# Half of the 1024-point token transform from cosine and sine sums, the other half from their difference, in a two-layer backbone on eight cores

### What does this kernel compute?

```python
def _fourier(u):
    B, T, _ = u.shape
    ug = u.reshape(B, T, F_GROUPS, F_GROUP_CH).astype(jnp.float32)
    y = jnp.fft.fft2(ug, axes=(1, 3), norm='ortho').real
    return y.reshape(B, T, F_WIDTH).astype(u.dtype)
```

### What does the change do?

The latent transform multiplies by the cosine and sine tables of the first 512 frequencies alone and keeps the two sums apart: their sum is frequency f, their difference frequency 1024 - f, written backwards. Frequency 512 comes from a sum with alternating signs ("ny"). Each layer so has 4 "d1k" groups of 8 matmuls and two table loads, where it had 8 and four. The second half's places (units 42 to 48) are gone; the "ada" slabs, the gate pieces from 4 on, and ScalarE's two functions for the gates move to other units.

```diff
 FILL_A = [(n, "u", n) for n in range(6)] + [
 ...
-    (22, "d1k", 0), (23, "d1k", 1), (25, "d1k", 2), (26, "d1k", 3), (28, "ada", 5)]
+    (22, "d1k", 0), (24, "d1k", 1), (27, "d1k", 2), (29, "d1k", 3), (30, "ny", 0), (33, "ada", 5)]
 FILL_Z = [(51, "tr", 2), (52, "tr", 3)]
 FILL_E = [(NU, "tr", 4), (NU, "tr", 5)]
-FILL = [FILL_A + [(32, "ada", 6), (44, "d1k", 4), (45, "d1k", 5), (47, "d1k", 6), (48, "d1k", 7)] + FILL_Z
-        + [(56, "ada", 7), (62, "ada", 8), (68, "ada", 9), (75, "ada", 10)] + FILL_E,
-        FILL_A + [(42, "d1k", 4), (43, "d1k", 5), (45, "d1k", 6), (46, "d1k", 7)] + FILL_Z
-        + [(55, "ada", 6), (62, "ada", 7), (70, "ada", 8)] + FILL_E]
+FILL = [FILL_A + [(37, "ada", 6), (42, "ada", 7)] + FILL_Z + [(57, "ada", 8), (66, "ada", 9), (74, "ada", 10)] + FILL_E,
+        FILL_A + FILL_Z + [(57, "ada", 6), (66, "ada", 7), (74, "ada", 8)] + FILL_E]
 ...
-GATE_AT = {10 * (n // 4) + 9 + 2 * (n % 4): n for n in range(18)}
+GATE_AT = {u: n for n, u in enumerate((9, 11, 13, 15, 23, 25, 29, 31, 33, 35, 39, 41, 43, 45, 50, 53, 56, 59))}
 ...
-ALOADS = [[("ada", l, 4), ("dft", l, 0, 0), ("dft", l, 0, 1), ("ada", l, 5)] + [("ada", l, 6)] * (l == 0)
-          + [("dft", l, 1, 0), ("dft", l, 1, 1)] + [("ada", l, s) for s in ((7, 8, 9, 10), (6, 7, 8))[l]] for l in range(DEPTH)]
+ALOADS = [[("ada", l, 4), ("dft", l, 1), ("dft", l, 0), ("ada", l, 5)] + [("ada", l, 6)] * (l == 0)
+          + [("ada", l, s) for s in ((7, 8, 9, 10), (6, 7, 8))[l]] for l in range(DEPTH)]
 ...
-            self.pool_dft(pool, l, 0)
+            self.pool_dft(pool, l)
             self.pool_ada(pool, l, 5)
             if l == 0:
                 self.pool_ada(pool, l, 6)
             self.pool_gates(pool, l, 1)
-            self.pool_dft(pool, l, 1)
             for n in ((7, 8) if l == 0 else (6,)):
                 self.pool_ada(pool, l, n)
             self.pool_gates(pool, l, 2)
 ...
             elif kind == "d1k":
-                pc, c, cs = n // 4, n // 2 % 2, n % 2
+
+                c, cs = n // 2, 1 - n % 2
                 if n == 0:
                     emptied("ab", 11)
                 if c == 0:
-                    self.pe_weight(pe, ("dft", l, pc, cs))
+                    self.pe_weight(pe, ("dft", l, cs))
                 for tc in range(8):
                     mm = pe.matmul(bk[:], lhsT=self.ABt[4 + tc][:, c * 256 + cs * 128:c * 256 + cs * 128 + 128],
-                                   rhs=self.w_view(("dft", l, pc, cs), 512)[:, tc, :], start=(n % 2 == 0 and tc == 0),
-                                   stop=(cs == 1 and tc == 7))
-                if cs == 0:
-                    return
+                                   rhs=self.w_view(("dft", l, cs), 512)[:, tc, :], start=(tc == 0), stop=(tc == 7))
+            elif kind == "ny":
+                for c in range(2):
+                    for tc in range(8):
+                        mm = pe.matmul(bk[:, 2 * c:2 * c + 2], lhsT=self.ABt[4 + tc][:, c * 256:c * 256 + 128],
+                                       rhs=self.bd[:, 256:258], start=(tc == 0), stop=(tc == 7))
 ...
-            if u == 17:
+            if u == 20:
 
                 act.wait_ge(self.g_ab, l + 1)
 ...
             elif kind == "ab":
-                if n == 11:
-
-                    dve.wait_ge(self.x_ps, FILLS[l]["d256", 0][1])
+                if n >= 8:
+
+                    dve.wait_ge(self.x_ps, FILLS[l]["d256", n // 2 - 4][1])
 ...
             elif kind == "d1k":
-                s0 = 512 + n // 4 * 512
-                out, src = self.foT[:, n // 2 % 2, s0:s0 + 512], bk[:]
+
+                c = n // 2
+                if n % 2 == 0:
+                    if c == 1:
+                        dve.wait_ge(self.x_ev, FILLS[l]["d1k", 1][1])
+                    dve.tensor_copy(out=self.fsin[:], in_=bk[:]).then_inc(self.x_ev, 1)
+                    return
+                dve.wait_ge(self.x_ev, v - 1)
+                dve.tensor_tensor(out=self.foT[:, c, 512:1024], in0=bk[:], in1=self.fsin[:], op=ALU.add)
+                dve.tensor_tensor(out=self.foT[:, c, 1535:1024:-1], in0=bk[:, 1:512], in1=self.fsin[:, 1:512],
+                                  op=ALU.subtract).then_inc(self.x_ev, 1)
+                return
+            elif kind == "ny":
+                out, src = self.foT[:, :, 1024], bk[:, 0:4:2]
 ...
-                c_dft1k=dft(1024), c_dft256=dft(256))
+                c_dft1k=np.ascontiguousarray(dft(1024)[:, :, 0:512]), c_dft256=dft(256))
```

More of the change, by code:

```diff
@@ L91, in _fills @@
         for _, kind, n in FILL[l]:
-            if kind == "d1k" and n % 2 == 0:
-                table[kind, n] = (g, None)
-                continue
             if kind == "ada":
@@ L117 @@
 FILLS = _fills()
-GROUPS = [[k for k in FILLS[l] if FILLS[l][k][1] is not None] for l in range(DEPTH)]
+GROUPS = [list(FILLS[l]) for l in range(DEPTH)]
 ADA_IDX = {(l, s): 12 * l + s for l in range(DEPTH) for s in range(12)}
@@ L222, in declare_io @@
         self.c_sel = self.din("c_sel", [128, 2, 8, 128])
-        self.c_bd = self.din("c_bd", [128, 256])
-        self.c_dft1k = self.din("c_dft1k", [2, 1024, 1024])
+        self.c_bd = self.din("c_bd", [128, 258])
+        self.c_dft1k = self.din("c_dft1k", [2, 1024, 512])
         self.c_dft256 = self.din("c_dft256", [2, 256, 256])
@@ L241, in memory @@
         self.sel = sb(st, "sel", [128, 2, 8, 128], BF16)
-        self.bd = sb(st, "bd", [128, 256], BF16)
+        self.bd = sb(st, "bd", [128, 258], BF16)
         self.dft256 = sb(st, "dft256", [128, 2, 2, 256], BF16)
@@ L341, in mem_mixers @@
         self.foT = sb(ph, "foT", [128, 2, T], BF16)
-        self.ABt += [sb(ph, "ABt%d" % t, [128, 512], BF16) for t in range(7, 11)]
-        self.ABt.append(self.ABt[0])
+        self.ABt.append(sb(ph, "ABt7", [128, 512], BF16))
+        self.fsin = sb(ph, "fsin", [128, 512], F32)
+        self.ABt += self.ABt[0:4]
     def semaphores(self, st):
@@ L437, in w_used @@
         if w[0] == "dft":
-            return self.x_ps, FILLS[l]["d1k", 4 * w[2] + 3][1]
+            return self.x_ps, FILLS[l]["d1k", 3][1]
         if w[0] in ("wpa", "wpmf"):
@@ L604, in pool_program, with pool_dft @@
                                    landed, 16)
-    def pool_dft(self, pool, l, pc):
-        for cs in range(2):
-            self.pool_square(pool, ("dft", l, pc, cs), self.c_dft1k[cs][:, pc * 512:(pc + 1) * 512], 512)
+    def pool_dft(self, pool, l):
+        for cs in (1, 0):
+            self.pool_square(pool, ("dft", l, cs), self.c_dft1k[cs], 512)
     def pool_om(self, pool, l):
@@ L929, in fill @@
             bk = banks[6 + g % 2]
-            if g >= 2 and not (kind == "d1k" and n % 2 == 1):
+            if g >= 2:
                 emptied(*GROUPS[l][g - 2])
@@ L1730, in dve_attention @@
             for at, kind, n in FILL[l]:
-                if at == u and (kind, n % 2) != ("d1k", 0):
+                if at == u:
                     taken(kind, n)
@@ L2014, in _consts @@
     ang = 2.0 * np.pi * np.outer(c, c) / 64.0
-    bd = np.zeros((128, 256), np.float64)
+    bd = np.zeros((128, 258), np.float64)
     for g in range(2):
@@ L2018, in _consts @@
         bd[g * 64:(g + 1) * 64, 128 + g * 64:128 + (g + 1) * 64] = np.sin(ang) / 8.0
+    bd[:, 256:258] = np.where(np.arange(128) % 2 == 0, 1.0, -1.0)[:, None] / 32.0
     def dft(n):
```

### Where does the old version spend its time?

The page is one execution under the profiler, slowest core; times in us unless marked ns, Lnnn a source line. Parts: engine busy times, 40 slices in busy tenths (PEclk is TensorE's granted clock), DMA queues, the critical chain, the costliest instruction groups (busy, mean ns, idle before and its releaser), DMA issues.

```text
span 1989.2 us, 29648 instructions; the slowest of 8 cores (1978.4 to 1989.2 us)
## 1 busy us (share of the span) xinstructions
PE 1721.9 (87%) x10840; PEld 853.0 (43%) x10840; DVE 788.6 (40%) x1177; ACT 689.7 (35%) x1034; POOL 363.0 (18%) x415
## 2 busy tenths in 40 slices
PE   5377487779999999999978848687899999999999
PEld 4143243554444444444434314355344444444454
DVE  1526574264444511211126657417444552121111
ACT  3633466632222711111135345573222262111111
POOL 2008302261111010000001830207111100100000
PEclk8589688879999999999989969778899999999999
DMA  9920429677654235334563041664663433342562
GB/s 217 213 58 2 64 44 124 93 95 159 75 47 55 33 43 64 43 35 43 61 110 114 3 64 23 91 91 66 152 82 32 50 52 43 50 57 30 65 92 59
DMA packets 230268, 143.80 MB, mean 72 GB/s; under 512 B 103536, under 2 KB 214000, under 8 KB 230128
## 3 DMA queue, kind: packets, MB, share of 16 engines
q0 software_dynamic: 194160, 99.53, 41.9%
q1 hardware_dynamic: 35968, 42.38, 7.0%
HBM read 219.91 MB, written 21.50 MB: 121 GB/s over the span
## 4 chain that ended last, share of the span: by engine, by line
PE 74%; DVE 9%; ACT 5%; issue 5%; DMA 4%; POOL 1%; another core or an unknown queue 1%; DVEq 0%; ACTq 0%; POOLq 0%
PE bank L1228 23%; PE bank L1167 13%; PE bank L1244 11%; PE bank L1176 4%; PE bank L1197 4%; DMA adab_u<-w_ada 2%; PE bank L916 2%; PE bank L902 2%; DMA wb_u<-c_dft1k 2%; DVE cvb_u L1674 1%; PE bank L809 1%; PE bank L964 1%; PE bank L811 1%; PE bank L1127 1%; PE bank L937 1%
## 5 line engine op out<-in xcount | busy, mean ns | idle before, releaser
L1228 PE MATMUL bank<-hT_u,wb_u 128*128 128x512 bf16 x2112 | 456.2, 379 | 0.0
L1228 PEld LDWEIGHTS bank<-hT_u,wb_u 128*128 128x128 bf16 x2112 | 206.3, 98 | 249.4 <-issue 0.7
L1167 PE MATMUL bank<-hT_u,wb_u 128*128 128x512 bf16 x1152 | 262.0, 385 | 4.1 <-DVEq L1537 4.1
L1244 PE MATMUL bank<-hid_u,wb_u 128*128 128x512 bf16 x1056 | 235.4, 379 | 0.0
L1989 DVE TENSOR_TENSOR hid_u<-bank,fsl_u 128x512 bf16<-128x512 f32 x132 | 90.9, 691 | 348.5 <-ACT fsl_u L1523 348.5
L1407 ACT ACTIVATE PT_u<-bank 128x1024 bf16<-128x1024 f32 x176 | 171.9, 1027 | 95.3 <-PE bank L902 92.5
L1523 ACT ACTIVATE fsl_u<-bank 128x512 bf16<-128x512 f32 x132 | 78.6, 597 | 354.8 <-PE bank L1228 354.0
L1503 ACT ACTIVATE sg_u<-bank 128x512 f32<-128x512 f32 x144 | 86.0, 597 | 260.6 <-PE bank L1167 260.6
L1167 PEld LDWEIGHTS bank<-hT_u,wb_u 128*128 128x128 bf16 x1152 | 113.8, 99 | 144.2 <-issue 11.7
L1244 PEld LDWEIGHTS bank<-hid_u,wb_u 128*128 128x128 bf16 x1056 | 103.2, 98 | 119.7
L598 POOL DMA_DIRECT2D wb_u<-w_f x44 | 38.5, 890 | 435.2 <-PE bank L1228 357.4
(11 more groups left out here) (197 smaller groups left out, 2148.8 us busy)
## 6 DMA issues: line engine op xcount, KB each, us to landing
wb_u<-w_f POOLq DMA_DIRECT2D x44, 512.0 KB, 9.1
wb_u<-w_ada POOLq DMA_DIRECT2D x20, 1024.0 KB, 16.1
xs<-xT_u SPq DMA_DIRECT2D x6, 2048.0 KB, 28.7
wb_u<-w_in POOLq DMA_DIRECT2D x48, 256.0 KB, 6.8
xT_u<-xs SPq DMA_DIRECT2D x6, 2048.0 KB, 18.0
wb_u<-w_f POOLq DMA_DIRECT2D x16, 704.0 KB, 9.9
wb_u<-c_dft1k POOLq DMA_DIRECT2D x8, 1024.0 KB, 15.8
xtmp_u<-xin SPq DMA_DIRECT2D x12, 512.0 KB, 8.6
```

What stands on the lines that cost most here:

```text
L1167: mm = pe.matmul(banks[(6 * i + gi) % 8][:], lhsT=gv[:, k, gi * 128:(gi + 1) * 128], rhs=self.hT[:, k, tok], start=(k == 0), stop=(k == 7))
L1228: mm = pe.matmul(banks[(2 * i + gv) % 8][:], lhsT=wv[:, k, c0:c0 + 128], rhs=self.hT[:, k, tok], start=(k == 0), stop=(k == 7))
L1244: mm = pe.matmul(banks[FBANK[g % 5]][:], lhsT=wv[:, k, :], rhs=self.hid[:, k, nt * 512:(nt + 1) * 512], start=(k == 0), stop=(k == 21))
```

### How long did it take before?

| | us |
|---|---|
| median of 3 timed runs (lowest, highest) | 1995.13 (1995.03, 1998.36) |
| the profiled execution | 1990.73 |
| span of its slowest core | 1989.2 |
| spans of the eight cores | 1978.4 to 1989.2 |
| TensorE, VectorE, ScalarE, GpSimd busy in the span | 1721.9, 788.6, 689.7, 363.0 |

### Faster or slower?

The kernel now needs 0.81% less time.

The kernel after takes 1980.85 us (median; 1975.6 in its profiled execution), the ratio to the kernel before is 0.9919 with a 95% interval of 0.9905 to 0.9934: by the ratio about 16 us faster.

What follows compares the result with a forecast made beforehand. TensorE, walking 88 attention units in order and stopped by side jobs whose weights have not landed, was taken as the bound. Savings of 20 + 5 + 2, less 2 for low clock, made 25 us: 1970 us, range 1957 to 1984.

Steps and rivals of the forecast that it cites:

- Layer 1: Layer 1's attention, units 26 to 46: 43.4 us would fall to 23 plus about 1, saving some 19 to 20 us.
- The new wait in layer 0: Layer 0, unit 42: TensorE idles about 12 us for a slab load queued behind a gate copy needing unit 41's scan.
- Layer 0's sum: Layer 0's attention: four matmul groups and 6.3 us of load waits go, a new wait comes; 5 us saved.
- VectorE's extra work, "off the path": Both layers: VectorE gets about 1.4 us more work per layer, said to cost no time.
- ScalarE's functions three units later: Both layers: moving ScalarE's two gate functions three units later may save 1 or 2 us more in each.
- The way to the other side: Late slab load in layer 0, gate pieces crowding VectorE in both layers: units 30 to 60 lose savings, 2000 us; slower: 0.04.
- The sum: Whole kernel: 20 + 5 + 2 = 27, less 2 for slower units at a low granted clock: 25 us saved.

### Why was the prediction right, and what it missed?

The forecast was 25 us faster, 16 were measured; 1980.85 us lies near the slow end of the forecast range of 1957 to 1984. The main cause: in layer 1 TensorE no longer stops for the tables of the transform's second half, and that layer's attention falls from 148.4 to 129.8 us, while in layer 0 the old wait of 6.9 us is only exchanged for a new one of 11.9 us, for the load of a modulation slab, and attention stays at 144 us (144.6 before).

- **Layer 1: right.** The forecast counted units from the trace, with the pace of the later ones, and came to 19 to 20 us; 18.6 were measured. The larger part is not arithmetic. With nothing but the second tables' loads issued ahead of GpSimd's gate copies, the old kernel with all its matmuls had 137.3 us in that layer: 11.1 of the 18.6. The other 7.5 are about what the four groups of matmuls that are left out (some 1.8 us each, 7.2 in all, at the higher clock) and the moved side work (which put back gave 2.0 away) come to, less 1.7 us of longer waits for VectorE; this split is an estimate.
- **The new wait in layer 0: right in kind and size.** The forecast put TensorE's idle time at unit 42 at about 12 us, because the load of that unit's slab stands behind a copy that needs the scan of unit 41. It was 11.9 us. With the load issued ahead of the copy the wait was gone, layer 0's attention fell from 144.1 to 132.2 us, and the kernel took 1960.69 us (a single execution; before 1991.39 on that chip). With the gate pieces back at their old units the wait was 6.6 us and the layer took 138.1.
- **Layer 0's sum: the term that was mis-sized.** The forecast left 5 us of gain there beside that wait; 0.5 were measured. Its own terms don't give 5: four groups of matmuls at 1.8 us and 6.3 us of old load waits, less the new wait of 12, leave 1.5, and no row gives the rest. The waits came as put down (6.9 us old, 11.9 new, means of the cores). What it put at nothing is a longer wait of TensorE for VectorE's copies of finished head groups: 9.5 us in layer 0 after the change, 7.0 before. With no wait for a load in either, layer 0's attention took 132.2 us with the halved transform and 135.1 with the whole one: 2.9 us won, where 7.2 us of matmuls are left out; the waits for VectorE were 9.6 us there, and 5.7.
- **VectorE's extra work, "off the path": wrong at unit 38.** The forecast gave VectorE 1.4 us more per layer and no price. It was 1.5 (4.25 us of copies and sums of the transform, 2.77 before). At unit 38 of layer 0 VectorE is working without a gap, and TensorE goes on when the copy is done, 74.4 us behind the layer's first scores (74.0 before; means of the cores), though it stands there from 70.1 on (71.8 before): a wait of 4.4 us, and 2.2 before. With the gate pieces and ScalarE's functions back at their old units TensorE went on at 75.2 us, so the pieces' new places don't make this wait; that VectorE's extra work does was not tried by itself.
- **ScalarE's functions three units later: right, but given back.** 1 to 2 us in each layer were forecast. The first group of the transform does start 1.4 us sooner (47.8 us behind layer 0's first scores, not 49.2; with the functions and the gate pieces put back, 49.2 again). The wait at unit 38 takes it back: in layer 1, too, TensorE goes on from there no sooner than before (74.5 us, and 74.1).
- **The way to the other side.** A slab later than forecast and later gate pieces that crowd VectorE were named as what could eat the gain. The slab was not later (11.9 us of idle time, 12 forecast). The waits for VectorE did grow, by 2.5 us in layer 0 and 1.6 in layer 1, but with the gate pieces and ScalarE's functions at their old units they were 9.2 and 10.0 us, against 9.5 and 10.6: the new places are the smaller part.
- **The sum.** The two attention stages gave 19 us (18.6 and 0.5), 6 less than the 25 forecast, and 4.5 of the 6 are layer 0's term. Another 3 were lost outside: in the profiles (means of the cores) layer 0's attention began 1.7 us later, ahead of anything that the change touches, the stretch between the two attention stages took 1.1 us longer, and the one behind the second 1.7. These were not traced; the profiled spans differ by 14.6 us, the timed runs by 16.

The low clock behind a wait is part of its price. On core 1 the mean granted clock was 0.87 up to 304.70 us, and 0.56 from there to 331.80, with the idle stretches of 4.40 and 13.11 us in it; a score pair right behind them took 0.61 us, and 0.39 ahead of them. The Trainium skill ("TensorE: Matmul & The Clock Gate", Part 1) says that the array's clock has two levels, 1.2 and 2.4 GHz, and that an idle array falls to the lower one; this trace agrees.

### What carries over to other kernels?

Before a stage's arithmetic is cut, look at what ended the idle time in front of it: moving two load issues per layer ahead of a copy in the same queue gave 20 us, as much as the whole change (16 us), which halved the transform's matmuls. Where one engine issues loads and also waits for other engines, every load inherits the waits that stand ahead of it, so a side job that is moved must be checked against the last wait ahead of its load, and that wait against the engine that is running late. The Trainium skill ("DMA: Bandwidth & Descriptors", Rules for kernel authors) has the short form: issue the DMA early, wait on its semaphore late; issued 17 us ahead of its use the slab's load cost nothing here, and issued once TensorE was there it cost 12 us.

### What did the runs show of the hardware?

A scan of 12 partitions by 1024 elements took VectorE 2.27 to 2.34 us, and one elementwise operation on 64 partitions by 1536 elements 1.74: few partitions don't make a scan cheap. The sum and the backwards-written difference of the transform took 0.69 and 0.68 us, the same as a plain copy of 512 elements out of a bank (0.69): writing against the order of addresses cost nothing here.
